# Twelve places for expert chunks in every quad: one place per chunk index, and three small loads moved

## What was changed

Every chunk index of a quad has a place of its own in all quads: 0 to 5 in the ring, 6 over the late tables, 7 in a new buffer `apart`, 9 in `spare`, and 8, 10, 11 in the arena. A chunk is loaded again once the chunk of the same index in the quad before is done. The buffer's 16 KB per partition come from the descriptor reserve (`dynamic_dma_scratch_size=1024`). The stick-breaking tables move to the arena, and the layer-norm rows are loaded by SyncE, no longer by GpSimd. Chunks 6 and 7 of the second expert layer are issued during the stick-breaking stage; the state-space tables are issued before the first chunk of their stage, once chunk 6 of the last quad is done. Some semaphores are shared, to stay within their number.

```diff
-EXTRA = (6, 7, 8, 9, 10)
-TABLED = 10
-SPARE = 9
+IN_RING = RING
+TABLED, APART, SPARE = 6, 7, 9
+IN_ARENA = (8, 10, 11)
...
+        apart_w = sb("apart", SLOT_WORDS)
...
-                    order = (7, 0, 1, 2, 3, 6, 8, 10, 4, 5, 9, 11)
+                    order = (10, 7, 0, 1, 2, 3, 8, 11, 6, 4, 5, 9)
                 else:
-                    order = (0, 1, 2, 3, 6, 10, 4, 7, 8, 5, 9, 11)
+                    order = (0, 1, 2, 3, 8, 4, 10, 11, 5, 9)
                 for j in order:
-                    if j == QUAD_CHUNKS - 1:
-                        g, src = b0 + j, expert_chunk(layer, 0, j)
-                        sp.wait_ge(sem("half_done"), half_no(stage, "first"))
-                        sp.dma_start(slots[slot(g)][:, 0:half], src[:, 0:half])\
-                            .then_inc(w_in[slot(g)], 16)
-                        sp.wait_ge(chunk_done, b0 + 1)
-                        sp.dma_start(slots[slot(g)][:, half:], src[:, half:])\
-                            .then_inc(sem("m_tail_in"), 16)
+                    if j < IN_RING:
+                        load(b0 + j, expert_chunk(layer, 0, j))
+                        if j == 1 and stage == MOE0 and CONV in on:
+                            ln_rows_in(CONV)
                         continue
...
+                b, src = slot(b0 + QUAD_CHUNKS), expert_chunk(layer, 1, 0)
+                sp.wait_ge(sem("half_done"), half_no(stage, "first"))
+                sp.dma_start(slots[b][:, 0:half], src[:, 0:half]).then_inc(sem("m_head_in"), 16)
+                sp.wait_ge(chunk_done, b0 + 1)
+                sp.dma_start(slots[b][:, half:], src[:, half:]).then_inc(w_in[b], 16)
+
+                def again(i, j):
+                    sp.wait_ge(chunk_done, i * QUAD_CHUNKS + (b0 + j - QUAD_CHUNKS + 1))
...
+                for j in range(1, QUAD_CHUNKS):
+                    again(1, j)
                 with sp.Fori(2, QUADS) as i:
                     for j in range(QUAD_CHUNKS):
-                        b = slot(b0 + QUAD_CHUNKS + j)
-                        sp.wait_ge(chunk_done, i * QUAD_CHUNKS + (b0 + j - RING + 1))
...
+                        again(i, j)
...
-                        if stage == STICK and n == 2 and first < STICK:
-                            late_tables(LATE_STICK)
-                        elif stage == SSD and n == 2 and first < SSD:
-                            late_tables(LATE_SSD)
+                        if stage == STICK and n == 6:
+                            sp.wait_ge(sem("m_scattered"), SCATTERS * layer_no(MOE0))
+                            late_tables(sk_tables, LATE_STICK)
+                            for j in (TABLED, APART):
+                                held(j, expert_chunk(1, 0, j))
+                        elif stage == SSD and n == 0:
+                            sp.wait_ge(chunk_done, base[SSD] - QUAD_CHUNKS + TABLED + 1)
+                            late_tables(con[:, LATE_SSD], LATE_SSD)
...
-                        if closing and k == 0:
+                        if closing and k == 1:
                             pe.wait_ge(s("back_moved"), i + (n2 + 1))
                             closing(0)
-                        elif closing and k < 3:
+                        elif closing and k == 2:
                             pe.wait_ge(sem("ln_gain_moved"), rnd + 1)
-                            spin(4, SPINS if k == 1 else 1)
-                        elif k < 3 and not closing:
+                            spin(4, 1)
+                        elif k < 3:
                             spin(4)
...
-    nc = bacc.Bacc("TRN2", target_bir_lowering=False, num_devices=1)
+    nc = bacc.Bacc("TRN2", target_bir_lowering=False, num_devices=1,
+                   dynamic_dma_scratch_size=1024)
```

More of the change, by code:

```diff
@@ L175, in build @@
         at += STAGE_CHUNKS[n]
-    in_ring = [g for g in range(at) if not any(g - base[n] in EXTRA for n in (MOE0, MOE1)
-                                               if n in base)]
+    in_ring = [g for g in range(at)
+               if not any(0 <= g - base[n] < STAGE_CHUNKS[n] and (g - base[n]) % QUAD_CHUNKS >= IN_RING
+                          for n in (MOE0, MOE1) if n in base)]
     seq = {g: n for n, g in enumerate(in_ring)}
@@ L255, in build @@
                  for s in range(RING)]
-        sm = Region(whole=sb("small", 536), size=536)
+        sm = Region(whole=sb("small", 304), size=304)
         mv = sm(4, "p (t s) -> p t s", t=2)
@@ L281, in build @@
         root_w = sb("root_w", 3 * TOK)
-        x_in = sem("x_in")
+        x_in = sem("x_carried")
         x_late_in = sem("x_late_in")
@@ L288, in build @@
         w_in = [sem(f"w_in{s}") for s in range(RING)]
+        held_in = {j: sem(f"held_in{max(j, APART)}") for j in range(IN_RING, QUAD_CHUNKS)}
         chunk_done = sem("chunk_done")
@@ L362, in build @@
         assert r.at == SCRATCH
-        others = {SPARE: spare_w[:, :], TABLED: con[:, EARLY:EARLY + SLOT_WORDS]}
-        extra_words = [others[j] if j in others else r(SLOT_WORDS) for j in EXTRA]
-        extra = [w.rearrange("p (k n) -> p k n", k=4) for w in extra_words]
+        held_words = {SPARE: spare_w[:, :], TABLED: con[:, EARLY:EARLY + SLOT_WORDS],
+                      APART: apart_w[:, :]}
+        for j in IN_ARENA:
+            held_words[j] = r(SLOT_WORDS)
+        held4 = {j: w.rearrange("p (k n) -> p k n", k=4) for j, w in held_words.items()}
         pick_w = root_w[:, 0:2 * P].rearrange("p (t e s) -> p t e s", t=2, e=QUAD)
@@ L372, in build @@
         sk_a = [r(2 * HEAD_COLS, "p (h c) -> p h c", h=2)]
+        sk_tables = r(P + HEAD_COLS)
+        sk_from_on, sk_add = sk_tables[:, 0:P], sk_tables[:, P:]
         r = Region(SCRATCH)
@@ L539, in expert_chunk, with ln_rows_in, held @@
                 return a["expert_down"][layer, quad, j - 2 * QUAD]
+            def ln_rows_in(stage):
+                for k, v in enumerate((a["ln_mix_g"], a["ln_mix_b"])):
+                    sp.dma_start(lnr[:, k, :], v[stage // 2:stage // 2 + 1, :]
+                                 .broadcast_to([P, D])).then_inc(ln_in, 16)
+            half = SLOT_WORDS // 2
+            def held(j, src):
+                if j < QUAD_CHUNKS - 1:
+                    sp.dma_start(held_words[j], src).then_inc(held_in[j], 16)
+                    return
+                sp.dma_start(held_words[j][:, 0:half], src[:, 0:half]).then_inc(held_in[j], 16)
+                sp.dma_start(held_words[j][:, half:], src[:, half:])\
+                    .then_inc(sem("m_tail_in"), 16)
             def experts(stage, layer):
@@ L543, in experts @@
                 if stage == MOE0:
-                    order = (7, 0, 1, 2, 3, 6, 8, 10, 4, 5, 9, 11)
+                    order = (10, 7, 0, 1, 2, 3, 8, 11, 6, 4, 5, 9)
                 else:
-                    order = (0, 1, 2, 3, 6, 10, 4, 7, 8, 5, 9, 11)
-                half = SLOT_WORDS // 2
+                    order = (0, 1, 2, 3, 8, 4, 10, 11, 5, 9)
                 for j in order:
-                    if j == QUAD_CHUNKS - 1:
-                        g, src = b0 + j, expert_chunk(layer, 0, j)
-                        sp.wait_ge(sem("half_done"), half_no(stage, "first"))
-                        sp.dma_start(slots[slot(g)][:, 0:half], src[:, 0:half])\
-                            .then_inc(w_in[slot(g)], 16)
-                        sp.wait_ge(chunk_done, b0 + 1)
-                        sp.dma_start(slots[slot(g)][:, half:], src[:, half:])\
-                            .then_inc(sem("m_tail_in"), 16)
+                    if j < IN_RING:
+                        load(b0 + j, expert_chunk(layer, 0, j))
+                        if j == 1 and stage == MOE0 and CONV in on:
+                            ln_rows_in(CONV)
                         continue
[L558 to L561, removed]
+                    if j == 8 and stage == MOE0 and CONV in on:
                         sp.wait_ge(sem("cv_stages"), 4)
-                    elif j == 8 and stage == MOE0 and CONV in on:
+                    elif j == 11 and stage == MOE0 and CONV in on:
                         sp.wait_ge(sem("cv_mixed"), 4)
-                    elif j == 6 and stage == MOE1 and STICK in on:
+                    elif j == 8 and stage == MOE1 and STICK in on:
                         sp.wait_ge(sem("sk_scored"), SB_PAIRS)
-                    elif j == TABLED and stage == MOE1 and STICK in on:
-                        sp.wait_ge(sem("sk_later"), SB_PAIRS)
-                    elif j == 7 and stage == MOE1 and STICK in on:
+                    elif j == 10 and stage == MOE1 and STICK in on:
                         sp.wait_ge(sem("sk_o"), SB_PAIRS)
@@ L572, in experts @@
                         sp.wait_ge(sem("logits"), layer_no(stage))
[L573 to L583, removed]
+                    held(j, expert_chunk(layer, 0, j))
+                b, src = slot(b0 + QUAD_CHUNKS), expert_chunk(layer, 1, 0)
+                sp.wait_ge(sem("half_done"), half_no(stage, "first"))
```

(66 more changed lines are left out.)

## The computation

```python
def hierarchical_moe(x, rg_w, rg_b, re_w, re_b, w_up, w_down):
    ...                       # the two best of one group's 8 experts, for every token
    def expert_chunk(args):
        xc, e = args
        gate, up = jnp.split(jnp.matmul(xc, w_up[e]), 2, axis=-1)   # w_up[e]: 1024 x 1024
        return jnp.matmul(jax.nn.silu(gate) * up, w_down[e])        # w_down[e]: 512 x 1024
    ...
# first_block, for both layers: a mixer (conv_mixers, then stick_breaking_attention), then
        x = layer_norm(DEEPNORM_ALPHA * x + mix, ln_mix_g[layer], ln_mix_b[layer])
        ffn = hierarchical_moe(x, ...)
        x = layer_norm(DEEPNORM_ALPHA * x + ffn, ln_ffn_g[layer], ln_ffn_b[layer])
```

## Where the time went without the edit

| | |
|---|---|
| median of 3 runs | 1646.4 us (1646.31 to 1647.18) |
| span of the profiled execution | 1644.3 us |
| PE busy | 1552.6 us (94%) |
| PE in spins (L903) | 302.6 us |
| PE in up matmuls (L926) and down matmuls (L989) | 238.6 us and 113.5 us |
| data moved by DMA | 502.50 MB, mean 306 GB/s |
| DMA in slices 5 to 13 and 19 to 28 of 40 | 409 to 430 GB/s |
| PE waits of L926 for up chunks in the ring | 22.5 us in 28 waits |
| PE waits of L989 for down chunks in the ring | 8.9 us in 5 waits |

### Profiler output for the unedited kernel

How to read it: one execution, slowest core, us unless ns; L and a number is a source line. 1 busy time by engine, 2 the same in 40 slices (tenths; PEclk the granted TensorE clock), 3 DMA queues, 4 the chain that set the end, 5 groups by cost and what they waited for, 6 DMA issues and landing times.

```text
span 1644.3 us, 25079 instructions
## 1 busy us (share of the span) xinstructions
PE 1552.6 (94%) x10678; PEld 1034.0 (63%) x10678; DVE 476.5 (29%) x928; ACT 264.5 (16%) x667; POOL 78.1 (5%) x142
## 2 busy tenths in 40 slices
PE   9999999998989899999999998898999999999999
PEld 7855655555555576455556555554788778758874
DVE  4951000000000313440000000000445887245652
ACT  1020000000000112210000000001232343312331
POOL 0000000000000000000000000000000432101120
PEclk9999999999999999999999999999999999999999
DMA  9689999999999952499999999999343233333420
GB/s 387 270 326 373 422 428 428 428 426 430 428 427 426 424 201 102 152 422 409 427 429 426 430 427 428 428 427 426 155 154 128 91 141 110 146 108 149 154 103 26
DMA packets 38661, 502.50 MB, mean 306 GB/s; under 512 B 4288, under 2 KB 4544, under 8 KB 6208
## 3 DMA queue, kind: packets, MB, share of 16 engines
q1 hardware_dynamic: 38016, 499.42, 73.8%
q0 software_dynamic: 576, 2.10, 0.3%
HBM read 500.45 MB, written 1.05 MB: 305 GB/s over the span
## 4 chain that ended last, share of the span: by engine, by line
PE 77%; DMA 13%; DVE 6%; ACT 2%; issue 2%; SPq 0%; DVEq 0%; ACTq 0%
PE ps L903 12%; PE ps L926 10%; PE ps L1363 10%; DMA ring<-in_expert_up 9%; PE ps L766 8%; PE ps L989 7%; PE ps L798 6%; PE ps L882 4%; PE ps L948 4%; DMA ring<-in_expert_down 3%; DVE arena L2334 2%; PE ps L1320 2%; PE ps L1148 2%; PE ps L1169 2%; PE ps L831 1%
## 5 line engine op out<-in xcount | busy, mean ns | idle before, releaser
L903 PE MATMUL ps<-x_tok,tables_sb 128*128 128x256 f32 x1216 | 302.6, 392 | 0.0
L903 PEld LDWEIGHTS ps<-x_tok,tables_sb 128*128 128x128 f32 x1216 | 218.6, 189 | 102.5 <-issue 78.0
L926 PE MATMUL ps<-ring,arena 128*32 128x256 f32 x3968 | 238.6, 382 | 31.5 <-DMA ring<-in_expert_up 22.5
L926 PEld LDWEIGHTS ps<-ring,arena 128*32 128x32 f32 x3968 | 118.7, 109 | 140.3 <-issue 31.0
L766 PE MATMUL ps<-spare,ring 128*128 128x256 f32 x768 | 167.1, 380 | 1.1 <-DVE spare L2211 1.1
L2450 DVE TENSOR_TENSOR arena<-arena,ps 128x128 f32<-128x128 f32 x64 | 18.4, 288 | 498.3 <-ACT arena L1813 498.3
L766 PEld LDWEIGHTS ps<-spare,ring 128*128 128x128 f32 x768 | 145.5, 190 | 21.5 <-DVE spare L2211 1.3
L989 PE MATMUL ps<-ring,arena 128*32 128x512 f32 x928 | 113.5, 605 | 20.2 <-ACT arena L1808 11.3
L1363 PE MATMUL ps<-ring 128*128 128x256 f32 x480 | 110.5, 383 | 0.0
L1363 PEld LDWEIGHTS ps<-ring 128*128 128x128 f32 x480 | 89.5, 190 | 16.7 <-issue 4.6
L798 PE MATMUL ps<-ring,arena 128*128 128x512 f32 x224 | 98.6, 595 | 1.1 <-DVE arena L2386 0.6
(11 more groups left out here) (314 smaller groups left out, 1384.6 us busy)
## 6 DMA issues: line engine op xcount, KB each, us to landing
ring<-in_expert_up SPq DMA_DIRECT2D x124, 2048.0 KB, 20.7
ring<-in_stream SPq DMA_DIRECT2D x43, 2048.0 KB, 8.1
ring<-in_expert_down SPq DMA_DIRECT2D x42, 2048.0 KB, 24.5
ring<-in_expert_down SPq DMA_DIRECT2D x32, 1024.0 KB, 22.9
arena<-in_expert_up SPq DMA_DIRECT2D x4, 2048.0 KB, 11.6
arena<-in_expert_down SPq DMA_DIRECT2D x2, 2048.0 KB, 12.4
tables_sb<-in_expert_down SPq DMA_DIRECT2D x2, 2048.0 KB, 9.8
spare<-in_expert_down SPq DMA_DIRECT2D x2, 2048.0 KB, 10.2
```

What stands on the lines that cost most here:

```text
L903: pe.matmul(ps[:, b, 0:TOK], ident, x[:, 0, 0:TOK], start=True, stop=True, skip_group_check=True)
L926: ins = pe.matmul(ps[q * SLOTS:(q + 1) * SLOTS, 4 + e % 2, 0:TOK] .rearrange("p (g n) -> p g n", g=2), xg[:, 4 * half + k, e * SLOTS:(e + ...
```

## Expected

The weight stream was taken to bound both expert stages. A 4.9 us head start plus 1.6 us of refilling gave 6.5 us per stage, 13 us in all, so 1633 us was predicted, range 1625 to 1640.

## Timing with the edit

New time over old: 0.9922, so faster.

The changed kernel takes 1633.62 us (median of 4 runs, 1631.53 to 1636.90) against 1646.79 us (4 runs, 1646.31 to 1648.14): ratio 0.9922, 95% interval 0.9907 to 0.9937, or 13.2 us less (10.4 to 15.3 by the interval). The profiled execution took 1635.72 us, near the upper end of its runs, with a span of 1633.9 us, from its first to its last instruction.

The account below looks back on a forecast made before the run.

Parts of the forecast that it names:

- What bounds the stages: Both expert stages: the weight stream holds them, 4.9 us per chunk at 428 GB/s; only idle DMA time can be won.
- The main cause: First quad: chunk 11 loads earlier, its old moment starts the next quad's chunk 0; the stream runs 4.9 us ahead.
- The moved tables and rows and the order of the spins: Tables and rows are few bytes beside the gain; the last quad's spins only change order.
- The sum: Both expert stages: 6.5 us in the first, the same expected in the second, 13 us in all.
- a head start of one chunk: Start of each expert stage: the whole weight stream runs one chunk, 4.9 us, ahead.
- refilling the first quad's places: First quad: places refill as used, without waiting for six ring slots; the stretch at 411 GB/s gives back 1.6 us.
- The two stages: First expert stage gains 6.5 us; the second the same, with chunks 6 and 7 loading during attention.
- TensorE can follow: Expert stages: TensorE keeps up with the earlier stream, since its waits for ring chunks add to 31.4 us.
- The other side: SyncE's single order loses the head start to gates, such as 3 us of state-space tables; near 1650 us; slower 0.05.

## Looking back

### Why the prediction was right, and where its sum does not add up

**What bounds the stages: right.** The prediction said that the expert stages are held by the weight stream, and that only idle time of the DMA can be won. Before and after, the stream runs at 428 GB/s through most of a stage, and a variant of the changed kernel that only moved TensorE's waits inside a stage (chunks 6 and 7 on semaphores of their own) took 1634.43 us, no better than the change itself. The Trainium skill ("DMA: Bandwidth & Descriptors", section "Where 436 GB/s comes from") puts the ceiling of the ports into SBUF at 435 GB/s. The stretch from 380 to 500 us, at 428, lies just under it; that the ports are what limits this stream, no run here shows.

**The main cause: right.** The gain comes from loads that may start earlier in the first quad of each stage, and from twelve places that let the stream keep that lead. With the old release rules put back (chunk 11 of the first quad late, every later load released as before) and everything else of the change kept, the kernel took 1646.49 us, ratio 1.0003 (0.9991 to 1.0016) to the kernel before: the 13.2 us lie there, to within the 2.6 us that this interval leaves open. TensorE's clock is no rival: the mean granted clock was 0.999 in the profile before and 0.995 in the one after. The moved tables and rows and the order of the spins are worth nothing that can be measured, as forecast, and so are chunks 6 and 7 loaded during attention when the stream behind them is held back.

**The sum: 13 us forecast, 13.2 us measured, and the close hit is in part luck.** The interval allows 10.4 to 15.3 us, and the profiled pair of executions shows 10.4. The prediction added a head start of one chunk, 4.9 us in each stage, and 1.6 us in each for refilling the first quad's places without waiting for six ring slots, as if each stood by itself. The runs that put the rules back split it otherwise. In them chunk 11 of the first quad is loaded early, into its place in the arena at 92 us, or late, once the first chunk is half used. The traces, one of each kernel, are read at the start of the state-space stage, behind both expert stages; the times are medians against the kernel before:

| chunk 11 of the first quad | a later load waits for the chunk | state-space stage starts | ahead of before | time | faster than before |
|---|---|---|---|---|---|
| late | six before it (*) | 1163.02 | 0.8 us | 1646.49 us | 0.8 us slower |
| early | six before it | 1162.58 | 1.2 us | 1645.35 us | 0.3 us |
| late | twelve before it | 1158.23 | 5.6 us | 1643.20 us | 2.5 us |
| early | twelve before it | 1151.11 | 12.7 us | 1633.62 us | 13.2 us |

(*) The second quad's first six chunks are also released later there, as in the kernel before: five wait for one chunk more, the sixth for the first quad's last chunk. In the other three they are not, so the gain in the third row is not that of the room alone.

What traces and times both show is that the two are not terms of a sum: the early chunk without the room is worth 1.2 us at most, the later loads released as in the change, without the early chunk, 2.5 to 5.6 us, and both together 12.7 to 13.2 us. How large each is stays open: the refilling was put at 3.2 us, between the two readings, and the early chunk, put at 9.8 us, brings 7.1 us on top of the room by the traces and 10.7 us by the times. A chunk won at the start is kept only if the stream may run more than six chunks ahead of TensorE, while TensorE goes through the first quad. With six, SyncE issued nothing from 139 to 162 us, and the stream lost 4.9 us more there than in the kernel before: the whole chunk.

**The two stages: not equal.** The prediction took 6.5 us for each; in the traces the first gave 7.7 and the second 5.0. The second's shortfall of 1.5 us goes with the joint wait for chunks 6 and 7, on which TensorE waits until both have landed: from the start of attention to that of the state-space stage the kernel before takes 600.1 us, the changed kernel 595.1, and with semaphores of their own for the two chunks 593.2. But there the first stage ended 0.7 us later and the median did not fall, so this cause is not shown.

**TensorE can follow: right.** The prediction held the 31.4 us of TensorE's waits for chunks in the ring to be room enough. They fell to 13.9 us, so the stages still wait for the stream, but little is left. In the last quad of the second stage TensorE waits for a chunk only once, and from there on for none (start, length, what, and the idle time before it):

```profile
1112.98 1.93 PE L940 MATMUL ps<-tables_sb,arena 128*32 128x256 f32 x32 [0.55 <-DMA apart<-in_expert_up]
```

With 0.55 us left there, TensorE's own work is nearly what ends this stage in this trace; that a longer head start would win little more there is argued from it, not shown.

**The other side: did not happen.** The prediction named one way to no gain: SyncE issues all loads in one order, and the change puts the state-space tables ahead of that stage's first chunk and a wait before the stick-breaking loads. TensorE waited for neither: the projection at the start of attention takes 27.82 us before and after, and that of the state-space stage starts when its normalized input is ready.

### What to carry to other kernels

Where a stream of weights holds a stage, find the moments when its queue is empty and ask which event each next load waits for; the gain is that idle time and no more. A head start needs buffers to be kept in: ask both how early the stream may begin and how far it may run ahead while the consumer is fast. Price the two together, not as a sum, and test them by putting back the release rule of each alone and then of both.

### What the runs showed of the hardware

The granted clock of TensorE cost part of the gain. Ten microseconds at the start of the state-space stage's projection, before (it starts at 1163.80):

```profile
1160.00:1170.00 10.00, 8.04 (x44) 6.84 (x43) 5.88 (x13) 1.55 (x6) 0.00 (x0) 1.00 0.10 44
```

and after (it starts at 1151.11):

```profile
1140.00:1150.00 10.00, 8.19 (x43) 6.84 (x41) 9.14 (x24) 4.67 (x14) 0.00 (x0) 0.95 0.69 292
1150.00:1160.00 10.00, 9.22 (x32) 7.46 (x31) 3.63 (x7) 0.00 (x0) 0.00 (x0) 0.70 0.00 0
```

TensorE had been idle for up to about a microsecond at a time between the small transposes before it, in both kernels. Of these two only the changed kernel shows the mean granted clock fall at this place, to 0.70, between the levels of 1.2 and 2.4 GHz, and 128 matmuls take 2.4 us longer; with chunks 6 and 7 on semaphores of their own they take 29.52 us.

In the changed kernel it fell during an expert stage as well, to 0.91 in the stretch from 450 to 470 us, where TensorE waits 4.5 us in one piece for chunks 6 and 7. Of the six such waits, those of 4.46, 3.55 and 2.77 us were followed by 32 matmuls that took 3.19, 3.48 and 3.32 us, and those of 1.53, 0.68 and 0.55 us by 32 that took 1.93. The length of a wait alone does not decide it: behind one of 2.11 us, with semaphores apart, 16 matmuls of a down chunk took 3.38 us, and behind one of 2.59 us in the kernel before 16 such took 1.92. The kernel before has a fall too, to 0.83 from 1130 to 1140 us, right behind a wait of 3.10 us. The page "TensorE: Matmul & The Clock Gate" of the Trainium skill, in its part on the clock gate, ties the clock to how busy TensorE has recently been; these stretches agree in kind.

The clock also goes with the spread of the times. Of the ten executions of the kernel with only chunk 11 put back late, the four from 1639.47 to 1641.68 us show a mean clock of 0.995 to 0.997, and the six from 1642.86 to 1646.06 us one of 0.992 or 0.993. So a part of a difference of 2 or 3 us between two medians can be the clock and not the stream. The four executions of the change lie at 1631.53 (twice), 1635.72 and 1636.90 us, the first two with a mean clock of 0.997, the others with 0.995 and 0.996. That gap of 4.2 us is more than the 2.4 us lost at the state-space stage; what the faster two were spared stays open, as no trace of them exists.
